# Halo rows' vector in PSUM, rotation tables and weight loads moved, and ten unread products after each value row of the second retrieval

## The diff under test

- The halo's vector stays in a PSUM tile of two banks, `pair`, for the halo's second to fourth round of dots; the first halo round still reads the copy in `gain_b`. TensorE makes the vector a second time after the last query of the first retrieval, as the queries use the same banks.
- The twelve products that make the rotation tables leave GpSimd's stream of gathers at the 32nd `u` row, and come after the 70th `v` row's gather.
- The gain row of the second retrieval is loaded after the weights of that retrieval, not ahead of them. The first output weights of the attention are loaded after 124 added `v` rows, not 126; the rest after 126 as before. The mask rows wait for the second making of the vector.
- After each of the first 55 `v` rows of the second retrieval, TensorE does ten bfloat16 products of 128 x 256 that nothing reads, into a PSUM bank that nothing uses then.

```diff
@@ -59,6 +59,9 @@
 OWN_ROWS = GROUP * TOPK
 
 
+FILLERS, BARE = 10, 8
+
+
 OWN_TURNS, HALO_TURNS = [0, 2, 4, 6], [1, 3, 5, 7]
 HALO_AT = HALO_TURNS[0] * TOPK
 
...
@@ -104,7 +107,9 @@
 
         acc = ctx.enter_context(nc.psum_tensor("acc", [P, D], F32))
         mid = ctx.enter_context(nc.psum_tensor("mid", [P, D], F32))
-        pb = {i: ctx.enter_context(nc.psum_tensor(f"bank{i}", [P, 512], F32)) for i in range(4, 8)}
+        pair = ctx.enter_context(nc.psum_tensor("pair", [P, D], F32))
+        pb = {4: pair[:, 0:512], 5: pair[:, 512:1024]}
+        pb.update({i: ctx.enter_context(nc.psum_tensor(f"bank{i}", [P, 512], F32)) for i in range(6, 8)})
         accs = [acc[:, 0:512], acc[:, 512:1024]]
         mids = [mid[:, 0:512], mid[:, 512:1024]]
 
...
@@ -320,14 +325,11 @@
                         .then_inc(sem("attn_loaded"), 16)
                     sp.dma_start(bqkv[at, :], qkv_bias[z].partition_broadcast(OWN)).then_inc(sem("attn_loaded"), 16)
                     sp.dma_start(sink[at, :], sinks[z].partition_broadcast(OWN)).then_inc(sem("attn_loaded"), 16)
-                sp.wait_ge(sem("mid_ready"), 4)
+                sp.wait_ge(sem("mid_ready"), 6)
                 for r in range(2):
                     sp.dma_start(mask[HD * r:HD * r + 1, :], key_mask).then_inc(sem("mask_loaded"), 16)
                     sp.dma_start(out_row[OWN * r:OWN * r + 1, :], rows[1:2, 512 * r:512 * r + 512]) \
                         .then_inc(sem("mask_loaded"), 16)
-                sp.wait_ge(sem("dot_done0"), 2 * OWN_ROWS)
-                sp.dma_start(gain_b[:, :], peer_gain[1].partition_broadcast(P)).then_inc(sem("gain_loaded1"), 16)
-
             sp.dma_start(xres[:, :], x_main).then_inc(sem("x_loaded"), 16)
             sp.dma_start(xe, x_prev).then_inc(sem("xe_loaded"), 16)
             for c in range(NSPLIT):
...
@@ -355,14 +357,18 @@
             attention_constants()
             sp.wait_ge(sem("q_mm"), PH)
             sp.wait_ge(sem("score_mm"), PH)
-            sp.wait_ge(sem("row_added0"), TOPK * PH - 2)
+            sp.wait_ge(sem("row_added0"), TOPK * PH - 4)
             for i in (D_WO, D_WO + 1, D_Q1, D_Q1 + 1, D_Q1 + 3, D_Q1 + 2):
                 dst, loaded, _n = direct_place(i)
-                if i == D_Q1 + 3:
+                if i == D_WO + 1:
+                    sp.wait_ge(sem("row_added0"), TOPK * PH - 2)
+                elif i == D_Q1 + 3:
                     sp.wait_ge(sem("q_proj"), 2)
                 elif i == D_Q1 + 2:
                     sp.wait_ge(sem("kv_mm"), 4)
                 sp.dma_start(dst[:, :], stream[NSPLIT + i]).then_inc(loaded, 16)
+            sp.wait_ge(sem("dot_done0"), 2 * OWN_ROWS)
+            sp.dma_start(gain_b[:, :], peer_gain[1].partition_broadcast(P)).then_inc(sem("gain_loaded1"), 16)
             sp.wait_ge(sem("out_ready"), 1)
             for half in range(2):
                 sp.dma_start(out[:, 512 * half:512 * half + 512], x2c[OWN * half:OWN * half + OWN, :]) \
...
@@ -482,14 +488,14 @@
 
                 v = 0
                 for at in range(TOPK * rounds):
-                    if layer == 0 and at == 2 * TOPK:
-                        rotation_tables()
                     gather_u(at // TOPK, at % TOPK)
                     while v < OWN_ROWS and (value_due(v) if layer == 0 else v + BEHIND) <= at:
                         gather_v(v)
                         v += 1
                 for later in range(v, TOPK * rounds):
                     gather_v(later)
+                    if layer == 0 and later == OWN_ROWS + 6:
+                        rotation_tables()
 
             pool.wait_ge(sem("gmlp_out"), 2)
             gathers(0)
...
@@ -993,7 +999,9 @@
                 first_route(layer)
                 peer_mid(layer)
                 for r in range(rounds):
-                    x_ = gain_b[:, :] if layer == 0 and group_of(r) else mid[:, :]
+                    x_ = mid[:, :]
+                    if layer == 0 and group_of(r):
+                        x_ = gain_b[:, :] if r == HALO_TURNS[0] else pair[:, :]
                     for k in range(TOPK):
                         g = r * TOPK + k
                         before = (ROUNDS[0] * TOPK // U_RING) * layer
...
@@ -1001,6 +1009,8 @@
                             dve.wait_ge(sem("mid_ready"), 2)
                         elif layer == 0 and g == HALO_AT:
                             dve.wait_ge(sem("halo_mid"), 2)
+                        elif layer == 0 and g == HALO_TURNS[1] * TOPK:
+                            dve.wait_ge(sem("mid_ready"), 6)
                         dve.wait_ge(sem(f"u_loaded{g % U_RING}"), 16 * (before + g // U_RING + 1))
                         nc.vector.scalar_tensor_tensor(u_rows[g % U_RING], u_rows[g % U_RING], 1.0, x_, ALU.mult, ALU.mult,
                                                        accum_out=dots[:, r, k:k + 1]).then_inc(sem("dot_done" + n), 1)
...
@@ -1380,7 +1390,7 @@
                     pe.wait_ge(sem("xn0_ready"), 1)
                     twin_mid(0, mids)
                     pe.wait_ge(sem("q_ready"), 2)
-                    twin_mid(1, [pb[4][:, :], pb[5][:, :]])
+                    twin_mid(1, [pb[4], pb[5]])
 
             def later_query(layer, v):
 
...
@@ -1391,8 +1401,17 @@
                         query(layer, r)
                         if v == 0:
                             score(layer, r)
+                if layer == 0 and v == 5:
+                    pe.wait_ge(sem("q_ready"), PH)
+                    twin_mid(1, [pb[4], pb[5]])
                 if layer == 0 and v in (8, 16, 24, 32):
                     score(0, 3 + v // 8)
+
+            def keep_warm():
+
+                warm = ones[:, :].bitcast(BF16)
+                for _ in range(FILLERS):
+                    nc.tensor.matmul(accs[1][:, 0:256], twin[:, :].bitcast(BF16)[:, 0:P], warm, start=True, stop=True)
 
             def add_rows(layer):
 
...
@@ -1410,6 +1429,8 @@
                     mm.then_inc(sem("row_added" + n if v < last else "peer_out" + n), 1)
                     if layer == 0:
                         own_attention(v)
+                    elif v < last - BARE:
+                        keep_warm()
 
             def keys_or_values(bank, x_, w, at=0):
                 for k in range(KT):
...
```

More of the change, by code:

```diff
@@ L623, in own_attention @@
                     act.wait_ge(sem("x1_own"), 1)
-                    nc.scalar.activation(pb[5][:, :], x1c, ACT.Square, accum_out=ss[:, 6:7]).then_inc(sem("ss_ready"), 1)
+                    nc.scalar.activation(pb[5], x1c, ACT.Square, accum_out=ss[:, 6:7]).then_inc(sem("ss_ready"), 1)
                 elif v == 84:
@@ L641, in own_attention @@
                     act.wait_ge(sem("q_tr"), 1)
-                    nc.scalar.copy(qk_T[:, 0:4, :].rearrange("p b t -> p (b t)"), pb[4][:, :]).then_inc(sem("q_T"), 1)
+                    nc.scalar.copy(qk_T[:, 0:4, :].rearrange("p b t -> p (b t)"), pb[4]).then_inc(sem("q_T"), 1)
                     act.wait_ge(sem("k_tr"), 1)
@@ L650, in halo_mid @@
                 for half in range(2):
-                    nc.scalar.copy(gain_b[:, 512 * half:512 * half + 512], pb[4 + half][:, :]).then_inc(sem("halo_mid"), 1)
+                    nc.scalar.copy(gain_b[:, 512 * half:512 * half + 512], pb[4 + half]).then_inc(sem("halo_mid"), 1)
             def expert_weights(layer):
@@ L714, in attention @@
                     act.wait_ge(sem("prob_tr"), r + 1)
-                    nc.scalar.copy(prob_T[:, r, :, :].rearrange("p b t -> p (b t)"), pb[4 + r][:, :]) \
+                    nc.scalar.copy(prob_T[:, r, :, :].rearrange("p b t -> p (b t)"), pb[4 + r]) \
                         .then_inc(sem("prob_T"), 1)
@@ L761, in first_norm @@
                 dve.wait_ge(sem("hT_tr"), 3)
-                nc.vector.tensor_tensor(heTf, pb[4][:, :].rearrange("p (k t) -> p k t", k=KT),
+                nc.vector.tensor_tensor(heTf, pb[4].rearrange("p (k t) -> p k t", k=KT),
                                         gain_tiles(0, 0, KT, OWN), ALU.mult).then_inc(sem("hTf_ready"), 1)
@@ L851, in x0_transposed @@
                     nc.vector.tensor_tensor(x_[:, 4 * half:4 * half + 4, :],
-                                            pb[4 + half][:, :].rearrange("p (k t) -> p k t", k=4),
+                                            pb[4 + half].rearrange("p (k t) -> p k t", k=4),
                                             gain_tiles(1, 4 * half, 4, P), ALU.mult).then_inc(sem("x0_T"), 1)
@@ L860, in folded_transposed @@
                     last = nc.vector.tensor_tensor(
-                        x1T[:, g, :, z, :], pb[4][:, :].rearrange("p (b z t) -> p b z t", b=4, z=2)[:, :, z, :],
+                        x1T[:, g, :, z, :], pb[4].rearrange("p (b z t) -> p b z t", b=4, z=2)[:, :, z, :],
                         gain[:, :, z].unsqueeze(2).broadcast_to([P, 4, OWN]), ALU.mult)
```

## The computation

```python
def token_block(args):
    xc, ic, gc = args
    u_sel = expert_u[ic]
    a = jax.nn.gelu(jnp.einsum('td,thkd->thk', xc, u_sel)) * gc
    v_sel = expert_v[ic]
    return jnp.einsum('thk,thkd->td', a, v_sel)

for i in range(DEPTH):
    h = rmsnorm(x, mix_norm_g[i])
    j = i // N_MIXERS
    if i % N_MIXERS == 0:
        x = x + chunk_gmlp(h, ...)
    else:
        x = x + window_sink_attention(h, ...)
    h = rmsnorm(x, ffn_norm_g[i])
    x = x + peer_layer(h, peer_w_query[i], ...)
```

## Baseline

| | |
|---|---|
| median of 3 runs | 876.93 us (874.03 to 879.41) |
| profiled execution, its own time | 881.17 us |
| its span, slowest core (5) | 879.4 us; the eight cores 863.8 to 879.4 us |
| gMLP and the norms around it | 0 to between 200 and 300 us |
| first retrieval, dots and own `v` rows | then to about 500 us: transfers busy 0.97 to 1.00, granted clock 0.50 of full speed from 300 us |
| halo's `v` rows with the own attention | about 500 to 617 us: transfers busy 1.00 to 605 us, clock 0.87 to 0.97 |
| rest of the attention, first route | 617 to 658 us |
| second retrieval | 658 to 879 us: transfers busy 0.99 to 1.00 from 700 to 850 us, clock 0.50, at the end 0.78 |
| busy, share of the span | PE 64%, VectorE 56%, ScalarE 25%, GpSimd 51% |
| read from HBM | 269.8 MB, 307 GB/s over the span |

### One profiled run, no edit

One profiled execution on the slowest core, in us unless ns is written; L12 is line 12 of the kernel. 1 busy time (PEld: TensorE's weight loads), 2 busy tenths in 40 slices (PEclk: granted clock), 3 DMA queues, 4 the chain that ended last, 5 costly groups with the idle time before them and its releaser, 6 DMA issues.

```text
span 879.4 us, 8221 instructions; the slowest of 8 cores (863.8 to 879.4 us)
## 1 busy us (share of the span) xinstructions
PE 562.8 (64%) x2851; PEld 224.3 (26%) x2851; DVE 494.5 (56%) x1105; ACT 221.8 (25%) x463; POOL 448.3 (51%) x448
## 2 busy tenths in 40 slices
PE   4799999976573344434444367879684555556656
PEld 1366975433230010000000023322342100101111
DVE  4746899577396767868675410020349555455442
ACT  4645875221201110120121031220322210202110
POOL 6312380047487657658756845652007755546560
PEclk9699889996786555555555589999796655555578
DMA  9998849989998999999999999995969999999995
GB/s 269 342 330 297 254 173 332 319 316 318 305 349 272 331 327 329 332 335 318 337 342 335 306 326 320 319 334 203 315 259 293 337 302 326 303 309 326 326 353 194
DMA packets 62258, 270.63 MB, mean 308 GB/s; under 512 B 7395, under 2 KB 7779, under 8 KB 58378
## 3 DMA queue, kind: packets, MB, share of 16 engines
q0 software_dynamic: 55856, 202.76, 70.4%
q1 hardware_dynamic: 6362, 67.36, 22.6%
HBM read 269.83 MB, written 0.26 MB: 307 GB/s over the span
## 4 chain that ended last, share of the span: by engine, by line
DMA 56%; PE 22%; POOL 10%; DVE 6%; issue 4%; ACT 1%; DVEq 0%; POOLq 0%; ACTq 0%
DMA arena<-in_u_table,arena 34%; DMA arena<-in_v_table,arena 14%; DMA raw<-in_v_table,arena 7%; POOL arena L469 5%; PE acc L1253 4%; PE bank L1219 4%; DVE arena L1005 3%; PE mid L1187 3%; PE acc L1407 3%; PE bank L1201 2%; POOL arena L479 2%; DMA arena<-in_v_bias 1%; PE bank L1524 1%; PE bank L1328 1%; POOL raw L479 1%
## 5 line engine op out<-in xcount | busy, mean ns | idle before, releaser
L469 POOL DMA_INDIRECT arena<-in_u_table,arena x192 | 195.2, 1017 | 251.1 <-DVE arena L953 115.6
L1407 PE MATMUL acc<-raw,arena 128*64 128x512 f32 x424 | 164.5, 871 | 132.1 <-DMA raw<-in_v_table,arena 122.7
L1005 DVE SCALAR_TENSOR_TENSOR arena<-arena,mid 128x1024 f32<-128x1024 f32 x128 | 156.1, 1219 | 128.1 <-DMA arena<-in_u_table,arena 125.2
L1407 PE MATMUL acc<-arena 128*64 128x512 f32 x344 | 136.0, 878 | 112.7 <-DMA arena<-in_v_table,arena 108.5
L479 POOL DMA_INDIRECT raw<-in_v_table,arena x106 | 103.9, 980 | 50.1 <-PE acc L1407 29.0
L676 ACT ACTIVATE arena<-arena 128x4 f32<-128x4 f32 x48 | 9.9, 207 | 407.1 <-DVE arena L1005 407.1
L479 POOL DMA_INDIRECT arena<-in_v_table,arena x86 | 88.4, 1027 | 31.3 <-issue 17.5
L743 DVE TENSOR_TENSOR wsp<-raw,wsp 128x2048 bf16<-128x2048 f32 x36 | 85.5, 2405 | 27.5 <-ACT wsp L510 27.5
L1005 DVE SCALAR_TENSOR_TENSOR arena<-arena,gain_b 128x1024 f32<-128x1024 f32 x64 | 78.3, 1223 | 40.2 <-DMA arena<-in_u_table,arena 39.6
L1407 PEld LDWEIGHTS acc<-raw,arena 128*64 128x64 f32 x424 | 32.3, 175 | 254.2 <-issue 185.0
L1407 PEld LDWEIGHTS acc<-arena 128*64 128x64 f32 x344 | 26.1, 177 | 208.9 <-issue 181.3
(11 more groups left out here) (272 smaller groups left out, 598.7 us busy)
## 6 DMA issues: line engine op xcount, KB each, us to landing
raw<-in_stream SPq DMA_DIRECT2D x25, 2048.0 KB, 12.1
wsp<-in_stream SPq DMA_DIRECT2D x5, 2048.0 KB, 18.5
arena<-in_u_table,arena POOLq DMA_INDIRECT x192, 16.8
raw<-in_stream SPq DMA_DIRECT2D x4, 512.0 KB, 10.9
raw<-in_v_table,arena POOLq DMA_INDIRECT x106, 21.7
arena<-in_v_table,arena POOLq DMA_INDIRECT x86, 20.9
xres<-in_x_main SPq DMA_DIRECT2D x1, 512.0 KB, 5.2
arena<-in_mix_main POOLq DMA_DIRECT2D x1, 512.0 KB, 12.6
```

What stands on the lines that cost most here:

```text
L469: pool.indirect_dma_start(u_rows[g % U_RING], None, u_tables[layer], bass.IndirectOffsetOnAxis(ap=expert[:, r, k:k + 1], axis=0)) \
L1005: nc.vector.scalar_tensor_tensor(u_rows[g % U_RING], u_rows[g % U_RING], 1.0, x_, ALU.mult, ALU.mult, accum_out=dots[:, r, k:k + 1]).then_ ...
L1407: mm = nc.tensor.matmul(acc_[OWN * half:OWN * half + OWN, :], diag[v % DIAGS], v_row(layer, v)[:, 512 * half:512 * half + 512], start=laye ...
```

## Forecast, written ahead of the run

The prediction took transfers to set the pace where the change acts. Its sum was 876.9 - 1.5 (tables) - 1.6 (gain row) - 1 (clock) + 2 (filler backlog), about 875 us, between 865 and 884 us.

## On the chip

Faster: a run takes 0.81% less time than it did.

The changed kernel takes 871.19 us, the median of 20 runs (868.29 to 898.12), beside 879.29 us (873.56 to 895.32, 20 runs) of the kernel before on the same chip. The ratio is 0.9919, with a 95% interval of 0.9899 to 0.9940: about 7 us, 0.8% faster. The profiled execution took 874.38 us, with spans of 859.9 to 872.6 us; core 3 was its slowest.

What follows compares the result with a forecast made beforehand.

Steps and rivals of the forecast that it cites:

- The transfers set the pace: Second retrieval: transfers are busy all the time, while TensorE works 30 of 50 us and VectorE 22.
- The tables' products: Rotation tables' twelve products: an estimated 0.5 us each, 6 us of GpSimd, mostly hidden; 0 to -3 us, -1.5 in the sum.
- the full queue: At the rotation tables' products: a full queue of gathers hides most of their 6 us of GpSimd.
- The gain row: Its 0.5 MB leaves the saturated halo rows for a gap of transfers after all weights: -1.6 us at 326 GB/s.
- The vector in PSUM: Three of four halo rounds: dots cost 1219 ns with a PSUM vector, 1223 with SBUF, so nothing.
- The output weights two rows earlier: Attention's output weights: products, not those weights, end the chain there, so 0.
- The fillers: Second retrieval: warmth gains at most 1 or 2 us; TensorE falling behind costs 0 to +7, likeliest +2.
- the forecast's way to a slower end: Second retrieval's end: filler backlog delays the last fourteen fetches by 9 us, bare rows return 3; about 883 us.

## Looking back

### Why the prediction held in its range, with two terms too small and one left open

The forecast was 875 us, within 865 to 884, and 0.63 for a change within 1%. The kernel took 871.19 us, 0.81% under the kernel before (interval 0.60% to 1.01%), about 7 us, where the sum forecast about 2. The time lies in the stated range, which was 19 us wide, but the gain was more than three times the forecast one. The main cause of the outcome is in the first retrieval: with only two of the parts, the rotation tables behind the 70th value row's gather and the gain row's load behind the second retrieval's weights, the kernel took 0.9925 of the time before (0.9897 to 0.9953), as much as the whole change (0.9919). With everything but the fillers (the ten unread products after each value row of the second retrieval) it took 0.9943 (0.9923 to 0.9963), and with the fillers alone 0.9978 (0.9946 to 1.0009). Idle time of the transfers below is the length of a stretch less the time of its packets on the 16 DMA engines, in the mean of the cores.

**The transfers set the pace: right.** The stretch of the first retrieval's dots, 318.1 and then 315.4 us, lost 2.4 us of the transfers' idle time. The next one, to the copy of the halo's result, 107.5 and then 103.8 us, became shorter because the transfers had less to carry: with the gain row's load alone moved it took 104.4 us with no less idle time (8.1 and 7.8 us). The second retrieval, where TensorE's clock nearly doubled, did not become shorter.

**The tables' products, said to cost 6 us of GpSimd of which a full queue hides most, priced at -1.5 us: the step that failed is the full queue.** In the 15 us from the first product on, the transfers were idle for 3.1 us in the mean over four kernels with the products in the old place, and for 0.3 us at the same gather in kernels with them moved. The queue did hide the pause on some cores (0.2 and 0.8 us idle on two of the eight before) and not on others (6.4 and 7.0 us): where the seven gathers ahead were issued over 1.80 us apart, it was not full, as a row comes in 1.6. So this term was about 2.8 us of idle transfers, near the far end of the forecast's 0 to -3. The move alone took 0.9984 of the time before (0.9960 to 1.0009), 1.4 us less by the best estimate, which neither shows nor refutes that much in the time. The 6 us of GpSimd came out right in the mean (6.1 us on the eight cores, 4.6 to 7.6), but by luck: the forecast took 0.5 us a product where a twelfth of the 1536 ns product is 0.13, and gave no reason. Left alone a product takes 0.25 us, and beside dots that read their vector in SBUF up to 1.3 us.

**The gain row, priced at its 0.5 MB and 326 GB/s as -1.6 us: too small.** With that load alone moved the kernel took 0.9966 of the time before (0.9936 to 0.9997), about 3 us less, and over seven profiled kernels the stretch to the halo's result took 106.9 us with the load in its old place and 103.9 with it moved, 3.1 us less. While its 128 packets of 4 KB arrived, core 0's transfers fell from about 330 to 164 to 246 GB/s though their engines were busy. In the mean of the cores it kept 0.74 MB of gathers out, 0.22 MB more than its own bytes, 2.3 us at 328 GB/s; what made the rest of the 3.1 us is not shown. In the gap before the second retrieval the load costs nothing: from the copy of the halo's result to the sum behind the attention, and from there to the second retrieval's first dot, the changed kernel took 26.7 and 19.6 us beside 26.5 and 19.5.

**The vector in PSUM, priced at nothing: right**, with a ratio of 1.0008 (0.9989 to 1.0028) for that part alone. But the reason given, that a dot costs the same, missed an effect that does exist: the gathers are no longer held up (see the last section). It bought nothing in the time: behind the first 100 us of the dots the transfers were idle for 0.2 us at most in each 20 us before the change already, in the mean of the cores.

**The output weights two rows earlier, priced at nothing: not tried alone.** The kernels that had it filled about 2 us of the transfers' idle time ahead of the copy of the halo's result, and that stretch was no shorter for it (103.7 and 103.8 us, beside 103.5 without). The two moves without it gave as much as the whole change within the intervals, so it is not needed for the outcome.

**The fillers, -1 for the clock and +2 for the backlog, that is +1: open in the time, and the backlog is real but falls on single cores.** They raised the granted clock between 800 and 850 us from 0.53 and 0.57 (cores 3 and 5) to 0.93 and 1.00, and the second retrieval's dots took 198.0 us beside 197.5 before, at 330 and 332 GB/s beside 333 and 326. A row with its fillers took 1.01 + 1.20 = 2.21 us, close to the 2.3 us that the forecast put. On core 3 this was slower than the value rows came, and the time from its last dot to its last sum grew from 11.4 to 19.5 us, 8 us, where the forecast's way to a slower end, fillers holding up the last fetches, had put 6. The last nine rows have no fillers (the forecast counted eight) and took 7.90 us together. The other seven cores had 11.4 to 13.2 us there, none of the eight cores with the fillers alone had over 13.5, and without the fillers core 3 had 12.7. Core 3 was the slowest in that execution, 4 us above the next, so the fillers' backlog most likely set that execution's end. Why it fell on core 3 is open: core 2, with nearly the same clock from 700 to 800 us (0.79 and 0.81, beside 0.78 and 0.81) and TensorE as busy, had 11.4 us. Whether the fillers cost or save a microsecond or two of the median stays open too. Both best estimates say that they save about 2 us (0.9978 alone, and 0.9919 beside 0.9943 without them), against the forecast's +1, but the intervals do not settle it, and no stage of the second retrieval shows where it would come from.

### What to carry to other kernels

In a stretch that transfers bind, price a small job by whether the queue is full when it comes: look at how far apart the gathers ahead of it are issued, beside the time in which the transfers carry one row, and look at every core, as the same pause cost 0.2 us of idle transfers on one and 7.0 on another. Price a small load there by the rate while its packets arrive, not only by its bytes (here 3 us and not 1.6), and move it to a gap of the transfers. Before holding a clock up with spare products, look whether the engine's speed is in the chain at all, and whether a burst of rows comes faster than one row and its fillers take.

### What the runs showed of the hardware that was not expected

GpSimd's gathers, and its small products, stretch while VectorE multiplies two operands that both lie in SBUF. Between the first and the last dot of the first retrieval before the change, over eight cores, 618 gathers overlapped most with a dot that read `gain_b`, and took 1.26 us in the mean, 276 of them over 1.2 us. 632 overlapped with a dot whose vector was in PSUM, and took 0.95 us, none over 1.2. After the change the 443 beside a dot with the halo's vector in PSUM took 0.95 us too, none over 1.2, and the 147 beside the halo round that still reads `gain_b` 1.33 us.

The twelve small products show it too. Over the eight cores before, 48 that overlapped with a dot reading `gain_b` took 0.81 us in the mean, up to 1.32, and the 48 others 0.27 us. After the change none met such a dot, and all 96 took 0.24 to 0.28 us. With the products and the gain row's load moved but the vector left in SBUF, the 27 beside such a dot still took 0.65 us in the mean, up to 1.27, in the new place.

The Trainium skill, in "SBUF — State Buffer", section "Who interferes with whom", says that a VectorE instruction with two SBUF inputs contends with a GpSimd instruction that reads SBUF, since its second input comes through the read interface that they share, and that one with at most one SBUF input, outside its two-port modes, does not. The trace agrees: the tables' products took up to 1.32 us beside such dots and at most 0.28 us beside dots with the vector in PSUM, and the gathers follow the same split, 1.26 us and 0.95 us. Which part of a gather waits, the trace does not show.
